# Decoder trunk with sparse and forgetting attention: later value products, and two steps of the compressed branch on GpSimd

## The chip, the cores and the metric

The kernel runs on one core of one Trainium2 chip (trn2). The metric is the device time of one execution in microseconds. Three executions of the kernel before gave 1334.62, 1334.76 and 1339.34 us, so the median is 1334.76 us. The engines are named as in the profile: PE is TensorE (PEld its weight loads), DVE is VectorE, ACT is ScalarE, POOL is GpSimd, and SP is SyncE, which here only starts DMAs.

## The reference

The input x is one sequence of 512 rows of 1024 float32 values. Two layers follow each other, each a token mixer and a gated MLP with a causal convolution of width 3, and each of the four sub-layers ends with x <- LayerNorm(alpha * x + y). Layer 0 mixes by a native sparse attention (NSA, 16 heads in 4 groups), layer 1 by a forgetting attention (FoX). Cut to what matters here:

```
def nsa_mixer(x, w_in, b_gate, pe, phik_w1, phik_b1, phik_w2, phiv_w1, phiv_b1, phiv_w2, w_o):
    proj = x @ w_in
    q, kc, vc, ks, vs, kw, vw, gl = jnp.split(proj, cuts, axis=-1)
    gates = jax.nn.sigmoid((gl + b_gate).astype(jnp.float32))
    q_rot, k_slc, k_win = apply_rope(q), apply_rope(ks), apply_rope(kw)
    k_cmp = compress(kv_heads(kc), pe, phik_w1, phik_b1, phik_w2)   # gelu(blocks @ w1 + b1) @ w2
    v_cmp = compress(kv_heads(vc), pe, phiv_w1, phiv_b1, phiv_w2)
    ...
    p_c = masked_softmax(q @ k_cmp, ...);        o_c = p_c @ v_cmp
    p_s = masked_softmax(q_rot @ k_sel, ...);    o_s = p_s @ v_sel
    p_w = masked_softmax(q_rot @ k_band, ...);   o_w = p_w @ v_band
    return (gate0 * o_c + gate1 * o_s + gate2 * o_w) @ w_o
```

With 512 rows and 8 blocks of 64, the selection of 16 blocks takes every block, so that the selected branch is a causal attention over all keys; the window is 512 wide, so that its branch sees the same positions. The compressed branch has 31 blocks.

## The kernel before

Every product of float32 matrices is made of three matmuls in fp32r: high part by high part, and the two mixed ones. A weight chunk is loaded by SP into `raw`, ACT writes its high part `wh` (`hi`, L665), POOL the rest `wl` (`lo` and `lo_part`, L516 and L566), and PE's `kstep` (L1048 to L1050) uses them. Each engine has a block of its own in `build_trunk` with its work in a fixed order written by hand; semaphores tie the blocks. Each engine carries out its instructions in this order, so an instruction that waits holds all that stand behind it.

The NSA part is a loop over 4 groups of 32 loops; loop v of group g is unit u = 32 g + v, 128 units in all. A head is 8 units: w = u mod 8, four query tiles in the selected branch and four in the window branch, and tile i = u mod 4 has (i + 1) * 128 keys. The chain of a unit runs through all engines: scores on PE (`nsa_scores`, L1202), maximum on DVE (`unit_max`, L1645), exponential on ACT (`unit_exp`, L767), inverse on DVE (`unit_inverse`, L1652), scaling by inverse and gate on POOL (`pool_scale`, L575), turn on PE (`turn`, L1232), high part on ACT (`unit_hi`, L774), low part on DVE (`unit_lo`, L1656), value product on PE (`nsa_pv`, L1245 to L1248, once for two units). PE's loop v issues the scores of u + 2, some k steps of projections (a table, `NSA_STEPS`), the value product of an earlier pair, and the turn of u. In group 3 eight products of the out projection stand in the loop (table `NSA_EARLY`).

Between the units run the projections of later heads ("items", n = 4 g + k: keys, values and two pairs of queries of a group). PE makes one k step of it per loop, ACT copies the result out (`item_copy`, L745 and L747), SP swaps its halves and moves queries (`item_moves`), POOL applies the rotation (`rope_cos` L535, `rope_sum` L542, `rope_lo` L552 and L559), ACT makes high parts (`item_hi`, L757 and L760), DVE does its share (`item_dve`, L1637). PE's first k step of the next item waits for `item_copy`, as both use one bank.

The compressed branch works once for two heads (index j = u // 16): `cmp_scores` on PE (L1210), `cmp_mask`, maximum and `cmp_difference` on DVE (L1678 to L1685), `cmp_exp` on ACT (L804), `cmp_sum`, `cmp_inverse`, `cmp_gate`, `cmp_scale` on DVE (L1690 to L1706), `cmp_turn` on PE (L1221). `csm` is its tile of 128x256, `cstat` holds its statistics. Its values come from the products with `w2v` (L1301) ahead of the loop.

The end of a sub-layer is `down_pe`: a first tile's products, then for each tile m of four the last k steps of `down_product` (L1353 to L1356). `tile_turn` (L1344) turns the normed tile 0 for the next projection, before tile 2's k steps. The last LayerNorm of the program has a hand-written order of its own (`last_tiles`, L1803 to L1837).

## Time and profile before

| | |
|---|---|
| median of 3 runs | 1334.76 us |
| the profiled execution's own time | 1334.78 us |
| its span | 1332.9 us |
| busy: PE, DVE, ACT, POOL | 1306.0, 595.9, 676.1, 645.9 us |
| start and prologue | 0 to 80 us |
| NSA groups 0, 1, 2, 3 | 80 to 133, to 192.6, to 252.2, to 308.5 us |
| out projection and MLP of layer 0 | 308.5 to 690 us |
| FoX layer's attention | 690 to 945 us |
| MLP of layer 1, tail | 945 to 1310 us, to the end |

The span is the time from the first to the last instruction that the profiler recorded; the execution's own time has 1.9 us more around it. Times in rows count from the span's start. In a row of the timeline the first number is the start, the second the length (of all instructions of the row together), and the bracket says how long the engine had been idle before it and what released it. PE's matmuls overlap, so a row's length is not the step from one to the next. The cut into stretches is by the lines that run in them. A stretch's row has its length and then the busy time of PE, PEld, DVE, ACT and POOL, the granted clock of PE, the DMA share and GB/s.

### The profile page before, as it was taken

The page shows a single profiled execution, that of the slowest core. Times are in us where ns is not written, and L with a number is a line of the kernel's source. Part 1 is how long each engine was busy: PE and PEld are TensorE (multiplying, and loading weights), DVE is VectorE, ACT ScalarE, POOL GpSimd, SP SyncE. Part 2 cuts the span into 40 slices and gives each one's busy share as a digit, 9 for nine tenths or more (in the row PEclk, how much of TensorE's full clock was granted, in tenths as well). Part 3 has the DMA queues.
Part 4 walks back from the last instruction along what each step waited for, and adds up shares of the span by engine and source line. Part 5 has one row for each costly group of instructions (what it writes and reads, how often), then busy time and mean ns, then how long its engine had stood idle before and what let it go on. Part 6 is the DMA issues. An engine that isn't in the chain of part 4 may idle for free.

```text
span 1332.9 us, 19849 instructions
## 1 busy us (share of the span) xinstructions
PE 1306.0 (98%) x6842; PEld 1103.9 (83%) x6842; DVE 595.9 (45%) x1415; ACT 676.1 (51%) x1263; POOL 645.9 (48%) x491
## 2 busy tenths in 40 slices
PE   9999999989999999999999999999999999999997
PEld 6888888878988888888889888888898888888886
DVE  4367778782544443330015555555444444341005
ACT  4467777773454444441215877676444444443212
POOL 3478676763254444444434455444435444445442
PEclk9999999999999999999999999999999999999999
DMA  9643232214233333324323412223433333333311
GB/s 300 140 95 89 66 86 65 72 56 159 64 111 95 94 94 95 100 91 148 102 80 97 105 49 75 72 65 111 134 89 111 94 95 98 104 96 134 102 64 63
DMA packets 174349, 131.97 MB, mean 99 GB/s; under 512 B 24560, under 2 KB 158308, under 8 KB 174276
## 3 DMA queue, kind: packets, MB, share of 16 engines
q1 hardware_dynamic: 173076, 130.43, 33.7%
q8 instruction: 43, 0.70, 0.2%
q10 hardware_dynamic: 1200, 0.59, 0.2%
q14 instruction: 30, 0.25, 0.1%
HBM read 117.14 MB, written 4.39 MB: 91 GB/s over the span
## 4 chain that ended last, share of the span: by engine, by line
PE 90%; DVE 3%; ACT 2%; POOL 2%; issue 2%; DMA 1%; SPq 0%; DVEq 0%; ACTq 0%; POOLq 0%
PE ps L1048 17%; PE ps L1049 16%; PE ps L1050 16%; PE ps L1353 7%; PE ps L1356 7%; PE ps L1354 7%; PE ps L1232 3%; PE ps L1246 2%; PE ps L1202 2%; PE ps L1409 2%; PE ps L1405 2%; PE ps L1404 2%; PE ps L1245 1%; PE ps L1344 1%; ACT prob L767 1%
## 5 line engine op out<-in xcount | busy, mean ns | idle before, releaser
L516 POOL TENSOR_TENSOR wl<-raw,wh 128x1024 fp32r<-128x1024 f32 x153 | 366.5, 2402 | 492.2 <-ACT wh L665 492.1
L1048 PE MATMUL ps<-xh,wh 128*128 128x512 f32 x952 | 375.2, 394 | 5.9 <-ACT qf L747 5.1
L1049 PE MATMUL ps<-xl,wh 128*128 128x512 f32 x952 | 371.2, 390 | 0.0
L1050 PE MATMUL ps<-xh,wl 128*128 128x512 f32 x952 | 371.0, 390 | 0.0
L665 ACT ACTIVATE wh<-raw 128x1024 fp32r<-128x1024 f32 x191 | 200.0, 1050 | 189.7 <-PE ps L1356 176.2
L1048 PEld LDWEIGHTS ps<-xh,wh 128*128 128x128 f32 x952 | 178.8, 188 | 41.7 <-ACT qf L747 6.0
L1050 PEld LDWEIGHTS ps<-xh,wl 128*128 128x128 f32 x952 | 178.7, 188 | 38.6
L1049 PEld LDWEIGHTS ps<-xl,wh 128*128 128x128 f32 x952 | 178.9, 188 | 32.7
L1883 DVE SCALAR_TENSOR_TENSOR work<-ps,conv,work 128x511 f32<-128x511 f32 x88 | 66.0, 750 | 221.1 <-ACT work L913 154.8
L1353 PE MATMUL ps<-wh,gh 128*128 128x512 f32 x344 | 134.0, 390 | 0.0
L1354 PE MATMUL ps<-wl,gh 128*128 128x512 f32 x344 | 133.8, 389 | 0.0
L767 ACT ACTIVATE prob<-prob,negmax 128x128 f32<-128x128 f32 x192 | 107.5, 560 | 41.8 <-DVE negmax L1645 39.9
L1645 DVE CUSTOM_DVE_ANT_0 prob<-ps,seen 128x128 f32<-128x128 f32 x192 | 93.3, 486 | 68.0 <-PE ps L1490 47.2
L1854 DVE SCALAR_TENSOR_TENSOR ps<-xt,ps 128x512 f32<-128x512 f32 x28 | 18.8, 711 | 232.6 <-PE ps L1356 232.6
L566 POOL TENSOR_TENSOR wl<-raw,wh 128x512 fp32r<-128x512 f32 (+2 forms) x92 | 103.7, 1127 | 20.6 <-ACT wh L665 18.6
L774 ACT ACTIVATE pth<-ps 128x128 fp32r<-128x128 f32 x192 | 82.5, 430 | 52.2 <-PE ps L1232 51.3
L575 POOL TENSOR_SCALAR prob<-prob,rinv,gate 128x128 f32<-128x128 f32 (+3 forms) x128 | 79.4, 620 | 55.1 <-DVE rinv L1652 53.5
L1356 PE MATMUL ps<-wh,gl 128*128 128x512 f32 x344 | 106.0, 389 | 0.0
L1656 DVE TENSOR_TENSOR ptl<-ps,pth 128x128 fp32r<-128x128 f32 x192 | 93.1, 485 | 8.4 <-ACT pth L774 7.1
L1232 PE MATMUL ps<-ident,prob 128*128 128x128 f32 x480 | 86.3, 278 | 2.6 <-POOL prob L575 1.6
L916 ACT ACTIVATE gh<-work 128x512 f32 (+1 forms) x44 | 27.8, 632 | 118.5 <-DVE work L1895 118.5
L1356 PEld LDWEIGHTS ps<-wh,gl 128*128 128x128 f32 x344 | 64.6, 188 | 13.5
(236 smaller groups left out, 1999.1 us busy)
## 6 DMA issues: line engine op xcount, KB each, us to landing
raw<-in_ffn_w_up SPq DMA_DIRECT2D x88, 512.0 KB, 3.8
raw<-in_ffn_w_down SPq DMA_DIRECT2D x44, 512.0 KB, 3.6
raw<-in_fox_w_in SPq DMA_DIRECT2D x24, 512.0 KB, 4.6
raw<-in_nsa_w_in SPq DMA_DIRECT2D x11, 512.0 KB, 4.6
xt<-in_x SPq DMA_DIRECT2D x8, 512.0 KB, 5.5
raw<-in_nsa_w_in SPq DMA_DIRECT2D x16, 256.0 KB, 3.7
qs<-work SPq DMA_DIRECT2D x32, 128.0 KB, 2.3
raw<-in_nsa_w_o SPq DMA_DIRECT2D x8, 512.0 KB, 3.6
```

The source lines that it names most:

```text
L516: nc.gpsimd.tensor_tensor(wl[:, slot, :, :], raw[:, slot, :, :], wh[:, slot, :, :].bitcast(F32), ALU.subtract).then_inc(s_wl, 1)
L566: last = nc.gpsimd.tensor_tensor(wl[:, slot, k0:k1, :], raw[:, slot, k0:k1, :], wh[:, slot, k0:k1, :].bitcast(F32), ALU.subtract)
L665: nc.scalar.activation(wh[:, slot, :, :], raw[:, slot, :, :], ACT.Copy).then_inc(s_wh, 1)
L767: nc.scalar.activation(prob[:, u % 3, 0:n], prob[:, u % 3, 0:n], ACT.Exp, bias=negmax[:, b:b + 1], scale=-1.0, accum_out=psumrow[:, b:b + ...
L1048: nc.tensor.matmul(o, ah, bh, start=start, stop=False)
L1049: nc.tensor.matmul(o, ah, bl, start=False, stop=False)
L1050: return nc.tensor.matmul(o, al, bh, start=False, stop=stop)
L1232: last = nc.tensor.transpose(ps[:, BT + u % 2, kt * P:(kt + 1) * P], prob[:, u % 3, kt * P:(kt + 1) * P], ident[:, :])
L1353: nc.tensor.matmul(ps[:, 2 * m + h, :], a_h, hi_w[:, cs], start=start, stop=False)
L1354: nc.tensor.matmul(ps[:, 2 * m + h, :], a_h, lo_w[:, cs], start=False, stop=False)
L1356: last = nc.tensor.matmul(ps[:, 2 * m + h, :], a_l, hi_w[:, h * 512:(h + 1) * 512], start=False, stop=stop)
L1645: nc.vector.tensor_tensor_reduce(out=prob[:, u % 3, 0:n], in0=ps[:, BS + u % 2, 0:n], in1=seen[:, SEQ - n:SEQ], scale=-1.0, scalar=3e38, o ...
```

## The change

1. The two half loads of the first weight chunk move from ACT's DMA queue to SP's: one behind the first quarter of x, one behind the third.
2. On PE the `w2v` products go ahead of the first two scores.
3. `cmp_difference` and `cmp_scale` (8 + 8 operations) move from DVE to POOL: behind `pool_scale` of loops u mod 16 = 13 and u mod 16 = 0.
4. In the NSA loop the value product of a pair comes one loop later (even loops instead of odd ones), with a new end and a new table `NSA_EARLY`. On ACT `item_copy` goes ahead of `unit_exp`, and the high part of a chunk two loops later. The rotation's three steps on POOL, the keys' high parts on ACT, `item_dve` on DVE and the moves on SP come earlier; the selected keys get a semaphore of their own, `s_skh`.
5. `tile_turn` comes one k step later.
6. FoX's inverse on DVE goes ahead of the maximum.
7. In the tail the mean is computed from both sums at once, the square of the half means' gap on ACT, and one output DMA starts from ACT.

```
-NSA_EARLY = {8: (0, 0), 11: (1, 0), 14: (2, 0), 17: (3, 0), 20: (0, 1), 23: (1, 1), 26: (2, 1), 29: (3, 1)}
+NSA_EARLY = {8: (0, 0), 11: (1, 0), 16: (2, 0), 20: (0, 1), 22: (1, 1), 24: (3, 0), 26: (2, 1), 29: (3, 1)}
+LOW_PARTS = {1: (0, 3), 4: (3, 6), 5: (6, KB)}
...
@@ sync @@
+                if q == 0:
+                    sp.dma_start(raw[:, 0, 0:4, :], first_chunk[:, 0:4, :]).then_inc(s_w0, 16)
+                if q == 2:
+                    sp.dma_start(raw[:, 0, 4:KB, :], first_chunk[:, 4:KB, :]).then_inc(s_raw[0], 16)
...
-                if n > 9:
-                    item_moves(n - 7)
+                if n > 8:
+                    item_moves(n - 6)
...
@@ gpsimd @@
+            def cmp_difference(j):
+                pool.wait_ge(s_cmax, j + 1)
+                nc.gpsimd.tensor_tensor(csm[:, :, :], csm[:, :, :], cstat[:, 0, :].unsqueeze(2).to_broadcast([P, QT * 2, CS]),
+                                        ALU.subtract).then_inc(s_cdf, 1)
+            def cmp_scale(j):
+                pool.wait_ge(s_cg, j + 1)
...
             pool_scale(0)
+            cmp_difference(0)
...
                         pool_scale(u + 1)
+                    if u % 16 == 0:
+                        cmp_scale(u // 16)
+                    if u % 16 == 13 and u + 4 < NSA_UNITS:
+                        cmp_difference(u // 16 + 1)
                     if 3 < n <= NSA_ITEMS and before[1] != 2:
                         if w == 0:
-                            rope_cos(*before)
-                        if w == 2:
                             rope_sum(*before)
-                        if w in ((3, 4) if before[1] == 0 else (3,)):
+                        if before[1] == 0 and w in (2, 3):
                             pool.wait_ge(s_pr, u + 2)
-                            rope_lo(*before, w - 3)
-                    if u in (1, 2, 3):
-                        lo_part(9, 3 * (u - 1), min(3 * u, KB))
-                    if u // 8 < NSA_ITEMS - 2 and w in (5, 6, 7):
-                        lo_part(u // 8 + 10, 3 * (w - 5), min(3 * (w - 4), KB))
+                            rope_lo(*before, w - 2)
+                        if before[1] and w == 2:
+                            pool.wait_ge(s_pr, u + 2)
+                            rope_lo(*before, 0)
+                    if n < NSA_ITEMS and n % 4 != 2 and w == 6:
+                        rope_cos(*divmod(n, 4))
+                    if u // 8 < NSA_ITEMS - 1 and w in LOW_PARTS:
+                        lo_part(u // 8 + 9, *LOW_PARTS[w])
...
@@ scalar @@
-            act.dma_start(raw[:, 0, 0:4, :], first_chunk[:, 0:4, :]).then_inc(s_w0, 16)
-            act.dma_start(raw[:, 0, 4:KB, :], first_chunk[:, 4:KB, :]).then_inc(s_raw[0], 16)
...
+                    if n < NSA_ITEMS and w == 5:
+
+                        item_copy(*divmod(n, 4))
                     if u + 2 < NSA_UNITS:
                         unit_exp(u + 2, (u + 2) % 4)
...
-                    if u // 8 < NSA_ITEMS - 2 and w == 4:
+                    if u // 8 < NSA_ITEMS - 2 and w == 6:
                         hi(u // 8 + 10, (u // 8 + 10) % R)
...
+            act.wait_ge(s_lt, 4)
+            nc.scalar.activation(gap_squared[:, :], negmean[:, 3:4], ACT.Square, bias=last_mean[:, 1:2]).then_inc(s_gq, 1)
...
@@ tensor @@
-                    if u == NSA_UNITS - 1:
-                        second_tile(C_WO0, oh, ol, NSA_UNITS, 0, (0, 1))
-                    if u % 2 and u >= 3:
-                        nsa_pv((u - 3) // 2)
+                    if u % 2 == 0 and u >= 4:
+                        nsa_pv((u - 4) // 2)
                     turn(u, v % 4)
...
-            second_tile(C_WO0, oh, ol, NSA_UNITS, 0, (2, 3))
+            nsa_pv(NSA_UNITS // 2 - 2)
+            second_tile(C_WO0, oh, ol, NSA_UNITS, 0, range(4))
             nsa_pv(NSA_UNITS // 2 - 1)
...
                 for m in range(QT):
-                    if m == 2 and turn_banks:
-                        tile_turn(n, 0, turn_banks[0])
                     for k in range(nk - R, nk):
+                        if m == 2 and k == nk - R + 1 and turn_banks:
+                            tile_turn(n, 0, turn_banks[0])
...
@@ vector @@
-                    if 3 < n <= NSA_ITEMS and n % 4 != 3 and w == 1:
+                    if 3 < n <= NSA_ITEMS and n % 4 != 3 and w == 0:
                         item_dve(*divmod(n - 1, 4))
...
-                nc.vector.tensor_scalar(last_mean[:, 1:2], zsum[:, 3, 1:2], -2.0 / D, None, ALU.mult).then_inc(s_lt, 1)
-                dve.wait_ge(s_lt, 3)
-                nc.vector.tensor_scalar(half_gap[:, :], last_mean[:, 0:1], last_mean[:, 1:2], 0.5, ALU.subtract, ALU.mult).then_inc(s_lt, 1)
-                nc.vector.tensor_scalar(negmean[:, 3:4], last_mean[:, 0:1], last_mean[:, 1:2], 0.5, ALU.add, ALU.mult).then_inc(s_lt, 1)
+                nc.vector.tensor_scalar(negmean[:, 3:4], zsum[:, 3, 0:1], zsum[:, 3, 1:2], -1.0 / D, ALU.add, ALU.mult).then_inc(s_lt, 1)
                 dve.wait_ge(s_lt, 4)
-                nc.vector.tensor_scalar(last_var[:, :], half_gap[:, :], half_gap[:, 0:1], None, ALU.mult).then_inc(s_lt, 1)
-                dve.wait_ge(s_lt, 6)
-                nc.vector.tensor_scalar(last_var[:, :], last_var[:, :], -1.0, first_var[:, 0:1], ALU.mult, ALU.add).then_inc(s_lt, 1)
                 half_scaled(3, 0)
+                dve.wait_ge(s_gq, 1)
+                nc.vector.tensor_scalar(last_var[:, :], gap_squared[:, :], -1.0, first_var[:, 0:1], ALU.mult, ALU.add).then_inc(s_lt, 1)
```

The `cmp_difference` and `cmp_scale` of the vector block are deleted with their calls.

ACT around loops 4 to 6 of the first head, where the first item after the prologue is copied out (`qf`), before:

```order
L767 ACTIVATE prob,psumrow<-prob,negmax 128x384
L774 ACTIVATE pth<-ps 128x128
L665 ACTIVATE wh<-raw 128x1024
L767 ACTIVATE prob,psumrow<-prob,negmax 128x512
L747 ACTIVATE qf<-ps 128x512
L774 ACTIVATE pth<-ps 128x2x128
L767 ACTIVATE prob,psumrow<-prob,negmax 128x128
```

and now:

```order
L791 ACTIVATE prob,psumrow<-prob,negmax 128x384
L798 ACTIVATE pth<-ps 128x128
L771 ACTIVATE qf<-ps 128x512
L791 ACTIVATE prob,psumrow<-prob,negmax 128x512
L798 ACTIVATE pth<-ps 128x2x128
L791 ACTIVATE prob,psumrow<-prob,negmax 128x128
L798 ACTIVATE pth<-ps 128x3x128
L692 ACTIVATE wh<-raw 128x1024
L791 ACTIVATE prob,psumrow<-prob,negmax 128x256
```

The copy stands ahead of the exponential of 512 columns instead of behind it, and the high part of a weight chunk behind three more steps.

POOL at the head that rotates keys (units 16 to 20), before:

```order
L535 TENSOR_TENSOR work<-work,cosT 128x512
L575 TENSOR_SCALAR prob<-prob,rinv,gate 128x384
L575 TENSOR_SCALAR prob<-prob,rinv,gate 128x512
L542 TENSOR_TENSOR work<-work 128x512
L575 TENSOR_SCALAR prob<-prob,rinv,gate 128x128
L559 TENSOR_TENSOR ks<-work,ks 64x512
L575 TENSOR_SCALAR prob<-prob,rinv,gate 128x256
L559 TENSOR_TENSOR kw<-work,kw 64x512
L575 TENSOR_SCALAR prob<-prob,rinv,gate 128x384
```

and now:

```order
L543 TENSOR_TENSOR work<-work,cosT 128x512
L586 TENSOR_SCALAR prob<-prob,rinv,gate 128x128
L586 TENSOR_SCALAR prob<-prob,rinv,gate 128x256
L599 TENSOR_TENSOR csm<-csm,cstat 128x256
L550 TENSOR_TENSOR work<-work 128x512
L586 TENSOR_SCALAR prob<-prob,rinv,gate 128x384
L577 TENSOR_TENSOR wl<-raw,wh 128x384
L586 TENSOR_SCALAR prob<-prob,rinv,gate 128x512
L570 TENSOR_TENSOR ks<-work,ks 64x512
L586 TENSOR_SCALAR prob<-prob,rinv,gate 128x128
L570 TENSOR_TENSOR kw<-work,kw 64x512
L586 TENSOR_SCALAR prob<-prob,rinv,gate 128x256
```

The compressed branch's scale (L599) stands in the queue between scalings, the rotation's sum right behind it, and the keys' low parts (`ks`, `kw`) come with the units one earlier.

PE at the end of the NSA loop, before:

```order
L1264 MATMUL ps<-pcs,vcs 128x512
L1232 MATMUL ps<-ident,prob 128x128 x5
L1048 MATMUL ps<-wh,oh 128x512
L1049 MATMUL ps<-wl,oh 128x512
L1050 MATMUL ps<-wh,ol 128x512
L1048 MATMUL ps<-wh,oh 128x512
L1049 MATMUL ps<-wl,oh 128x512
L1050 MATMUL ps<-wh,ol 128x512
L1246 MATMUL ps<-pth,vv 128x256
L1248 MATMUL ps<-ptl,vv 64x256
L1245 MATMUL ps<-ptl,vv 64x128
L1246 MATMUL ps<-pth,vv 128x128
```

and now:

```order
L1294 MATMUL ps<-pcs,vcs 128x512
L1262 MATMUL ps<-ident,prob 128x128 x7
L1276 MATMUL ps<-pth,vv 128x256
L1278 MATMUL ps<-ptl,vv 64x256
L1275 MATMUL ps<-ptl,vv 64x128
L1276 MATMUL ps<-pth,vv 128x128
L1078 MATMUL ps<-wh,oh 128x512
L1079 MATMUL ps<-wl,oh 128x512
L1080 MATMUL ps<-wh,ol 128x512
```

The turns of the last units follow each other, and the products of the out projection (`oh`) come behind a value product.

## Rows read from the trace of the kernel before

**Rows 1.** The page's first part: span, busy time and share of each engine

```profile
span 1332.9 us, 19849 instructions
...
PE 1306.0 (98%) x6842; PEld 1103.9 (83%) x6842; DVE 595.9 (45%) x1415; ACT 676.1 (51%) x1263; POOL 645.9 (48%) x491
```

**Rows 2.** The stretches of the four NSA groups: length, busy us of each engine (instructions)

```profile
80.00:133.00 53.00, 50.22 (x321) 43.35 (x320) 40.04 (x135) 41.49 (x108) 41.58 (x52) 1.00 0.36 86
133.00:192.60 59.60, 57.34 (x371) 50.09 (x370) 45.40 (x154) 46.01 (x120) 43.81 (x55) 1.00 0.31 76
192.60:252.20 59.60, 57.31 (x370) 50.05 (x369) 45.35 (x154) 46.03 (x120) 43.83 (x55) 1.00 0.29 76
252.20:308.50 56.30, 51.12 (x339) 43.55 (x338) 43.59 (x152) 41.23 (x114) 31.06 (x44) 1.00 0.15 43
```

**Rows 3.** The waits of PE over the whole span: releaser, us in total, times, longest

```profile
PE ps L1048 <- ACT qf L747: 5.1, 6, 1.2
PE ps L1246 <- DVE ptl L1656: 4.0, 6, 1.1
PE ps L1075 <- ACT wh L683: 1.8, 1, 1.8
PE ps L1232 <- POOL prob L575: 1.6, 4, 0.5
PE ps L1344 <- DVE xt L1871: 1.2, 3, 0.4
...
PE ps L1202 <- DMA qs<-work: 0.9, 1, 0.9
```

**Rows 4.** The timeline at 204 to 207.5 us, around the copy of a query pair

```profile
204.44 0.40 PE L1049 MATMUL ps<-xl,wh 128*128 128x512 f32 x1
...
204.67 0.39 PE L1050 MATMUL ps<-xh,wl 128*128 128x512 f32 x1
...
206.06 0.38 PE L1232 MATMUL ps<-ident,prob 128*128 128x128 f32 x2
...
206.19 0.42 PE L1202 MATMUL ps<-ks,qs 128*128 128x128 f32 x2
...
206.69 0.58 ACT L747 ACTIVATE qf<-ps 128x512 f32<-128x512 f32 x1
...
207.32 0.50 PE L1048 MATMUL ps<-xh,wh 128*128 128x512 f32 x1 [0.71 <-ACT qf L747]
```

**Rows 5.** The timeline of the start, ACT and PE

```profile
5.54 1.08 ACT L680 ACTIVATE xh<-ps 128x512 fp32r<-128x512 f32 x2 [1.85 <-PE ps L1065]
...
7.96 0.63 ACT L683 ACTIVATE wh<-raw 128x512 fp32r<-128x512 f32 x1 [1.33 <-DMA raw<-in_nsa_w_in]
...
8.64 0.50 PE L1075 MATMUL ps<-xh,wh 128*128 128x512 f32 x1 [1.83 <-ACT wh L683]
```

**Rows 6.** Groups of instructions by shape: busy us, mean ns of one | idle before

```profile
L566 POOL TENSOR_TENSOR wl<-raw,wh 128x256 fp32r<-128x256 f32 x15 | 11.1, 740 | 0.0
...
L1706 DVE TENSOR_TENSOR csm<-csm,cstat 128x256 f32<-128x256 f32 x8 | 3.9, 492 | 0.0
L1685 DVE TENSOR_TENSOR csm<-csm,cstat 128x256 f32<-128x256 f32 x8 | 3.5, 434 | 0.0
...
L1301 PE MATMUL ps<-w2v,ghid 128*31 128x64 f32 x16 | 1.1, 220 | 0.0
```

**Rows 7.** The timeline of POOL in a head that rotates keys

```profile
233.63 1.28 POOL L559 TENSOR_TENSOR ks<-work,ks 64x512 fp32r<-64x512 f32 x1 [2.44 <-ACT kw L760]
235.02 0.55 POOL L575 TENSOR_SCALAR prob<-prob,rinv,gate 128x256 f32<-128x256 f32 x1
```

**Rows 8.** The timeline at the turn of the first normed tile

```profile
334.07 1.09 PE L1344 MATMUL ps<-ident,xt 128*128 128x128 f32 x8 [0.41 <-DVE xt L1871]
```

**Rows 9.** The timeline of DVE in the tail

```profile
1326.08 0.21 DVE L1822 TENSOR_SCALAR squares<-negmean 128x1 f32<-128x1 f32 x1
...
1326.71 1.41 DVE L1792 SCALAR_TENSOR_TENSOR ps<-ps,negmean,work 128x512 f32<-128x512 f32 x2
```

More of the change, by code:

```diff
@@ L118, in build_trunk @@
         squares = sb("squares", [P, QT + 4])
-        half_gap, first_var, last_var, second_squares = [squares[:, c:c + 1] for c in range(QT, QT + 4)]
+        gap_squared, first_var, last_var, second_squares = [squares[:, c:c + 1] for c in range(QT, QT + 4)]
         std = sb("std", [P, QT])
@@ L383, in item_moves @@
                     move_queries(n - 1)
[L384 to L385 removed]
                 if n % 4 != 2:
                     swap_halves(n)
[L388 to L389 removed]
+                if n % 4 == 1:
+                    double_keys(n // 4)
             def load_item(n):
@@ L427, in load_out @@
                 for k in range(KB):
-                    if c0 == C_WO0 and k < 7:
-                        item_moves(NSA_ITEMS - 7 + k)
-                    if c0 == C_WO0 and k == 7:
+                    if c0 == C_WO0 and k < 6:
+                        item_moves(NSA_ITEMS - 6 + k)
+                    if c0 == C_WO0 and k == 6:
                         move_queries(NSA_ITEMS - 1)
@@ L501, in _ @@
                 m, half = n // 2, n % 2
+                if m == 2 and half:
+                    continue
                 if m == 2:
-                    sp.wait_ge(s_yp, half + 1)
+                    sp.wait_ge(s_yp, 1)
                 else:
@@ L747, in item_copy, with item_hi @@
                     nc.scalar.activation(qf[g % 2][:, k - 2, :], ps[:, BP, :], ACT.Copy, scale=SCALE).then_inc(s_pf, 1)
-            def item_hi(g, k):
+            def item_hi(g, k, keys=(0, 1)):
                 n, par, k = 4 * g + k, g % 2, KIND[k]
@@ L759, in item_hi @@
                     for h, rows in enumerate(halves):
-                        last = nc.scalar.activation((ks, kw)[h][par][rows, 0, :], rot1[rows, :], ACT.Copy)
-                    last.then_inc(s_ph, 1)
+                        if h in keys:
+                            nc.scalar.activation((ks, kw)[h][par][rows, 0, :], rot1[rows, :], ACT.Copy).then_inc((s_skh, s_ph)[h], 1)
             def unit_exp(u, i):
@@ L826, in _ @@
                         cmp_exp(u // 16 + 1)
-                    if n < NSA_ITEMS and w == 5:
-                        item_copy(*divmod(n, 4))
                     unit_hi(u, w % 4)
@@ L1042, in _ @@
             third_tile_by_inverse(1)
+            act.wait_ge(s_yp, 2)
+            act.dma_start(out[0, 2 * P:3 * P, 512:D], xt[:, 2, 512:D]).then_inc(s_out, 16)
         @block.tensor
@@ L1303, in _ @@
             last.then_inc(s_cmpo, 1)
+            pe.wait_ge(s_ge, 4)
+            nsa_scores(0)
+            nsa_scores(1)
+            values_turn(0, BO)
+            conv_turn(1, BT + 1)
             for g in range(GROUPS):
@@ L1756, in _ @@
                         cmp_mask(j)
-                    if w == 5 and following:
-                        cmp_difference(j)
                     if w == 6 and following:
```

43 lines of the change are left out of this document (17 added, 26 removed).

## The prediction

> **What bounds the kernel now.** The page's first part comes first: PE is busy 98% of a span of 1332.9 us, DVE, ScalarE and GpSimd (POOL) 45 to 51% [rows 1]. So only two things can move the time: less work on PE (the change takes none away) or fewer stops of PE. The stretches say where the stops are: PE is idle 2.78, 2.26, 2.29 and 5.18 us in the four groups of the sparse attention [rows 2]. The waits of PE say on what [rows 3]: 5.1 us for ScalarE's copies of the projected queries, 4.0 us for the low parts of the probabilities, 1.8 us once for the first weights, 1.6 us for GpSimd's scaling, 1.2 us before turns of a normed tile, 0.9 us for a DMA of the queries. A stop costs more than its idle: a product is shown 0.39 to 0.40 us long while the next one begins 0.23 us after it [rows 4], and that overlap of 0.16 us is missing at every stop. Each stop below is therefore its idle plus 0.16.
>
> **The sum, against the profiled execution's 1334.78 us** (the median of the runs is 1334.76, so nothing has to be carried over).
>
> *Start.* PE stands 1.83 us for ScalarE's high part of the first half chunk, which waited for the DMA; ScalarE had ended its two copies at 6.62 [rows 5]. If the half lands with the first quarter of x, wh begins at 6.62, takes 0.63, and PE starts near 7.3 instead of 8.64: **-1.3**, between -1.4 and 0 (SP's queue now carries the half between two quarters of x, which then land later; PE's turns of x wait for those).
>
> *w2v products ahead of the first scores.* The 16 products last about 1.1 us [rows 6] and would cover the DMA wait of 0.9 [rows 3]: -1.0. Against it GpSimd's new wait for the gated inverse at u = 0 holds its in-order queue, and the compressed turn comes two loops later. That chain (exponential, sum, inverse, gate, scale) shows in no row as a wait of PE now; I bound it by nothing and by the largest wait in a group with the largest for a scaling, 1.2 + 0.5 = 1.7 [rows 3], and take the middle, 0.9. Together **-0.1**, between -1.0 and +0.7.
>
> *Groups 0 to 2.* Idle is 7.3 us [rows 2]. Nine stops are long: six for query copies (5.1 us) and three for GpSimd's scaling in the heads that project keys (about 0.47 each, 1.4 together; the fourth of the row stands in group 3) [rows 3]. With 9 x 0.16 that is 8.8; the remaining 0.8 us of idle lies in small stops, which may lose up to 0.16 each. ScalarE's copy now goes ahead of the exponential. Today the product ends near 205.06, the copy begins at 206.69 and PE is released at 207.32, 0.71 us late [rows 4]. With the copy first, it begins when the product ends: 0.39 (the product's length) + 0.58 (the copy) + 0.05 (the gap from 207.27 to 207.32) is 1.02, of which PE covers 0.23 by the product's pitch and 0.39 by turns and scores (206.06 to 206.45). A loss of 0.40 (0.24 of it shown as idle) is left at each of nine copies: 3.6. In the keys head the scaling ends at 235.57 and PE turns right behind it, 0.47 late, since the in-order GpSimd had stood 2.44 us for ScalarE's keys [rows 3, 7]. The early release of the selected keys removes that, but the head gains a scale operation on GpSimd, 0.74 us by the two-input row of the same tile, where DVE took 0.49 and 0.43 [rows 6]. Between 0.62 (as now) and 1.36 (0.74 more) I take 0.9, as part of the 2.44 comes back: 2.7 for three heads. 8.8 - 3.6 - 2.7 = 2.5, and 0.5 for the small stops: **-3.0**, between -7 and +1.
>
> *Group 3.* Value products one loop later have their low parts ready: 4.0 + 6 x 0.16 = 5.0 gone [rows 3]. The later moves of the queries go with SP's moves one load earlier: up to -1.0, taken from the rest of the idle (5.18 - 4.0 = 1.2) [rows 2, 3]. But PE then runs ahead until it meets the next link of the same chain (scores, maximum, exponential, inverse, scaling, turn). At the end, turn(127) stands right behind turn(126), where six products of the out projection stood between, and the 512-wide units, whose exponential and scaling are longest, meet a loop with few projections in it. I count 1 for turn(127) and 2 for the wide units, so **-3.0**, between -6.0 (no new wait) and 0 (the chain takes all back).
>
> *Tile turns.* Three stops of 0.41 and less [rows 3, 8] end because the turn stands one k step later, behind six products (6 x 0.23 = 1.4 us): 1.2 + 3 x 0.16 = **-1.7**, between -1.7 and -1.0.
>
> *Tail.* The half scaling waits behind four small DVE operations; the second of these starts at 1326.08 and the scaling at 1326.71 [rows 9]. Now it follows the mean directly: **-0.6**, between -0.9 and -0.2; the square of the gap goes to ScalarE, beside it.
>
> *The rest.* FoX's inverse ahead of the maximum, the low parts for later chunks, DVE's 16 operations fewer: PE waits for DVE there in no long row; **-0.1**, between -0.5 and +0.5.
>
> Sum: -1.3 - 0.1 - 3.0 - 3.0 - 1.7 - 0.6 - 0.1 = -9.8, so **1325.0 us**. What covers the edits priced at nothing is PE's own work, and the DVE queue is two operations shorter per pair of heads. If the small stops were to grow, they would be late scalings, in the keys head first.
>
> **A rule against one step.** The row prices a two-input GpSimd operation on this tile at 0.740 against 0.492 and 0.434 on DVE, a factor of 1.5 to 1.7 [rows 6]. The Trainium skill (GPSIMD Engine Reference, 4.1 Engine selection) sends elementwise work on a tile to VectorE, as GpSimd is about twice as slow for two inputs; by it the scale would take 0.98, 0.24 more in each of three keys heads, and the sum would be 1325.7. It speaks against this part of the change; the trace agrees in sign and has a smaller factor.
>
> **Rivals.**
> 1. *The chain takes the gains back.* The waits of PE move from copies and low parts to scalings. For it: the keys head's scaling ends only just before its turn [rows 7], and in group 3 PE already outruns the low parts by up to 1.1 us [rows 3]. Against: a stop of PE at value products is at a later link of the chain than the turn, and outside the keys heads PE hardly ever waits for a scaling. Groups 0 to 2 then give 0 and group 3 -1.5: 1325.0 + 3.0 + 1.5 = **1329.5**.
> 2. *The first half chunk comes no sooner.* For it: the half waits for the same transfers of x, whichever queue names it; against: it now stands ahead of three quarters of x. The term is 0 and the time **1326.3**. The Trainium skill (DMA: Bandwidth & Descriptors, Issuing engines are not separate DMA queues) says that transfers started on different engines share the same 16 DMA engines and that only the issuing time differs. By that rule this rival holds; the trace so far shows only that the half landed 1.3 us after ScalarE was free [rows 5].
> 3. *Slower: GpSimd's in-order queue becomes the bound.* Each of the 16 moved operations waits for DVE (maximum or gate). While it waits, the next unit's scaling waits behind it, and PE's turn behind that. DVE ran them in its own order and held nobody. With a mean hold of 0.9 us (0.74 of work and little slack) it is 16 x 0.9 = 14.4, so 1325.0 + 14.4 = **1339.4**. It decides from a mean hold of 9.8 / 16 = 0.6 us on. Against: a head has 14.9 us (59.6 / 4), and GpSimd is busy 44 us of 59.6 in a group [rows 2], so outside the keys head it has slack to catch up.
> 4. *A larger gain.* The copies' stops vanish wholly and no new wait comes up in group 3: -3.6 - 2: **1319.4**.
>
> **How the numbers follow.** The forecast (1321 to 1328.5) gets 0.62, rival 1 0.20, rival 2 0.04, rival 3 0.07, rival 4 0.07. The likeliest time is 1325.0. The range runs from 1318.5 (rival 4 with a little of the bounds) to 1331.5 (rival 1 with 2 us of its own), leaving out rival 3 and the tails. A measurement of this kernel can tell about 0.5%, that is under 1328.1 or over 1341.4. Faster by that: 0.60 of the forecast, 0.03 of rival 1, 0.04, 0.07, together 0.74. Slower: the worse half of rival 3, 0.03. Within: 0.23.
>
> **What would show it.** PE's waits for the copies fall from 5.1 to about 2.2 over nine stops of 0.24; those for low parts at value products vanish; new waits at turns, in the keys heads (0.7 each) and from the middle of group 3; none before the tile turns; PE's first product near 7.3; the tail 0.6 shorter between its last product and the end. The first value to look at is PE's idle by group: I expect 1.6 in each of groups 0 to 2 and 2.6 in group 3. The forecast is wrong if a group idles more than before, and rival 3 is right if the idle stands before turns released by GpSimd in every second head, with a moved operation just ahead in its queue.

## The result and the profile after

The changed kernel takes **1331.44 us** (median of 12 runs, 1330.56 to 1332.72), the kernel before 1334.83 (12 runs): ratio 0.9975, interval 0.9967 to 0.9983. That is 3.4 us less, where 9.8 were forecast: the right sign, a third of the size. It lies above the forecast's own interval (1321 to 1328.5) and just inside the outer range (to 1331.5), whose end stood for rival 1 with 2 us of its own. The profiled execution took 1331.83 us with a span of 1330.0, 2.9 less than before.

The page's first part and the NSA stretches of the changed kernel (columns as in [rows 1] and [rows 2]):

```profile
span 1330.0 us, 19849 instructions
...
PE 1307.4 (98%) x6842; PEld 1104.8 (83%) x6842; DVE 590.6 (44%) x1397; ACT 672.5 (51%) x1264; POOL 650.4 (49%) x507
```

```profile
80.00:133.00 53.00, 51.38 (x331) 44.20 (x330) 38.96 (x136) 40.39 (x110) 42.64 (x54) 1.00 0.33 77
133.00:192.60 59.60, 57.97 (x373) 50.45 (x372) 43.79 (x153) 45.12 (x121) 45.90 (x59) 1.00 0.34 78
192.60:252.20 59.60, 57.87 (x371) 50.19 (x371) 43.67 (x153) 44.96 (x120) 46.09 (x59) 1.00 0.30 78
252.20:308.50 56.30, 49.70 (x329) 42.65 (x328) 40.68 (x142) 40.29 (x111) 33.38 (x47) 1.00 0.16 48
```

PE idles 1.62, 1.63 and 1.73 us in groups 0 to 2 (the forecast said 1.6), but 6.60 in group 3, where 2.6 were forecast and [rows 2] have 5.18. A group that idles more than before is the sign that the prediction itself named for being wrong. The waits of PE say on what it stops:

```profile
PE ps L1262 <- POOL prob L586: 4.3, 11, 1.1
PE ps L1262 <- DVE ptl L1686: 2.5, 6, 0.8
PE ps L1232 <- issue: 1.7, 1, 1.7
PE ps L1262 <- DVE negmax L1675: 1.7, 3, 0.6
PE ps L1078 <- ACT work L769: 1.2, 4, 0.3
...
PE ps L1078 <- ACT qf L771: 0.6, 2, 0.3
PE ps L1251 <- POOL csm L599: 0.4, 1, 0.4
PE ps L1105 <- ACT wh L707: 0.3, 1, 0.3
```

Against [rows 3]: no wait at a value product is left, and none before a tile turn. But turns (L1262) now wait 4.3 + 2.5 + 1.7 us, where they waited 1.6, and the scores of the last query pair (L1232 in this kernel, "issue") 1.7 us in one stop. The row "DVE negmax" is a scaling too: the turn at 115.24 starts behind a GpSimd scaling that ends at 115.19; three such stops stand in the keys heads (the heads in which keys are rotated). Of the 11 stops in the first row, six stand before turns of unit 3 of a head in groups 0 to 2, with 0.25 us of idle each, and five in group 3.

Aligned by the same instructions in each trace, the time between marks goes as follows. The marks are the start of a unit's first turn (turn(0), turn(96)), the second tile turn of layer 0's first LayerNorm, the start of the last product, and the end of the span. The rows of groups 0 to 2 and of group 3 are used for the experiments too (us):

| | before | after | forecast of the difference | measured |
|---|---|---|---|---|
| start to turn(0) | 77.06 | 76.24 | -2.3 | -0.8 |
| turn(0) to turn(96), groups 0 to 2 | 178.60 | 177.43 | -2.1 | -1.2 |
| turn(96) to second tile turn, group 3 | 87.55 | 88.03 | -3.6 | +0.5 |
| from there to the last product | 981.46 | 980.46 | -1.2 | -1.0 |
| last product to the end | 8.27 | 7.85 | -0.6 | -0.4 |

Group 3 alone misses by 4.1 us, the start by 1.5. (The stretches above are cut at fixed times. Between the marks the idle of groups 0 to 2 fell by 2.0 us, from 7.3 to 5.3, and the time by only 1.2.)

### The profile page after: what moved, and what is told of

It is laid out like the page before. It is cut to its first block, busy times and chain, and to the rows that moved or that the text cites. A ratio compares the mean times of both kernels' runs of the same rounds, so it can differ in the third digit from the quotient of the medians.

```text
span 1330.0 us, 19849 instructions
## 1 busy us (share of the span) xinstructions
PE 1307.4 (98%) x6842; PEld 1104.8 (83%) x6842; DVE 590.6 (44%) x1397; ACT 672.5 (51%) x1264; POOL 650.4 (49%) x507
## 4 chain that ended last, share of the span: by engine, by line
PE 86%; DVE 4%; ACT 3%; issue 3%; POOL 2%; DMA 1%; SPq 0%; POOLq 0%; ACTq 0%; DVEq 0%
PE ps L1078 16%; PE ps L1080 15%; PE ps L1079 15%; PE ps L1383 8%; PE ps L1384 8%; PE ps L1386 8%; PE ps L1262 3%; PE ps L1439 2%; PE ps L1435 2%; PE ps L1434 2%; PE ps L1276 2%; DVE prob L1675 2%; ACT prob L791 1%; PE ps L1232 1%; PE ps L1275 1%
## 5 line engine op out<-in xcount | busy, mean ns | idle before, releaser
L1262 PE MATMUL ps<-ident,prob 128*128 128x128 f32 x480 | 87.3, 280 | 8.9 <-POOL prob L586 4.3
L1262 PEld LDWEIGHTS ps<-ident,prob 128*128 128x128 f32 x480 | 57.9, 140 | 30.2 <-POOL prob L586 17.5
```

The source lines that it names most:

```text
L1262: last = nc.tensor.transpose(ps[:, BT + u % 2, kt * P:(kt + 1) * P], prob[:, u % 3, kt * P:(kt + 1) * P], ident[:, :])
```

## The experiments

"Span" is that of the profiled execution; medians are of 4 to 11 runs. All experiments start from the changed kernel unless the text says otherwise. Not undone by themselves were the new table `NSA_EARLY`, the later tile turn, FoX's order and the tail.

**1. The value products back at odd loops.**

```
-                    if u % 2 == 0 and u >= 4:
-                        nsa_pv((u - 4) // 2)
+                    if u == NSA_UNITS - 1:
+                        second_tile(C_WO0, oh, ol, NSA_UNITS, 0, (0, 1))
+                    if u % 2 and u >= 3:
+                        nsa_pv((u - 3) // 2)
...
-            nsa_pv(NSA_UNITS // 2 - 2)
-            second_tile(C_WO0, oh, ol, NSA_UNITS, 0, range(4))
+            second_tile(C_WO0, oh, ol, NSA_UNITS, 0, (2, 3))
```

> The changed kernel with its value products back at odd loops, one loop earlier, and the old end of the loop (the table of early products stays as changed). Chain theory: in group 3 PE waits for the chain of a unit (scores, maximum, exponential, inverse, scaling, turn, low part), whatever comes first in its queue, so the waits move back from turns to value products and group 3 keeps its length within 0.7 us; time 1331.0 to 1332.3. Rival (the later value products gained their 5 us and other parts lost it again): group 3 is 3 us or more longer, time 1334.5 or more.

Measured: **1324.87 us** (ratio to before 0.9926, 0.9913 to 0.9940). Both theories are wrong: undoing this part gains 6.6 us. Groups 0 to 2 take 171.25 us (177.43 in the changed kernel), group 3 takes 86.93 (88.03). Two later kernels (`warm_10` of experiment 8 and `values_later_group3` of experiment 6) run the same program in groups 0 to 2 and take 172.27 and 172.30, so the gain there is 5.1 to 6.2 us. The waits of PE:

```profile
PE ps L1276 <- DVE ptl L1687: 2.9, 6, 0.9
PE ps L1262 <- POOL prob L586: 2.3, 5, 1.1
...
PE ps L1232 <- issue: 0.8, 1, 0.8
```

No wait for a copy (qf, work) is in its longest ones. The timeline around a copy shows the reason. First the changed kernel, PE and ACT:

```profile
143.88 0.39 PE L1080 MATMUL ps<-xh,wl 128*128 128x512 f32 x1
144.11 0.38 PE L1262 MATMUL ps<-ident,prob 128*128 128x128 f32 x2
144.25 0.42 PE L1232 MATMUL ps<-ks,qs 128*128 128x128 f32 x2
144.31 0.60 ACT L771 ACTIVATE qf<-ps 128x512 f32<-128x512 f32 x1 [0.16 <-PE ps L1080]
...
144.96 0.50 PE L1078 MATMUL ps<-xh,wh 128*128 128x512 f32 x1 [0.29 <-ACT qf L771]
```

then the same place with the value products at odd loops:

```profile
142.35 0.39 PE L1080 MATMUL ps<-xh,wl 128*128 128x512 f32 x1
142.58 0.28 PE L1276 MATMUL ps<-pth,vv 128*128 128x256 f32 x1
...
142.78 0.60 ACT L771 ACTIVATE qf<-ps 128x512 f32<-128x512 f32 x1
...
143.45 0.45 PE L1294 MATMUL ps<-pcs,vcs 128*128 128x512 f32 x1
143.73 0.38 PE L1262 MATMUL ps<-ident,prob 128*128 128x128 f32 x2
143.87 0.42 PE L1232 MATMUL ps<-ks,qs 128*128 128x128 f32 x2
144.13 0.44 PE L1078 MATMUL ps<-xh,wh 128*128 128x512 f32 x1
```

The value product fills 142.58 to 143.73, between the projection's last product (w = 5) and the next one's first (w = 6), and the copy is over at 143.38. One loop later it stands behind that first product, and PE waits 0.29 us for the copy. This became the **cover theory**. Cover is work that PE has to do anyway and that runs while something else gets ready. At odd loops a value product stands ahead of the turns of tiles 1 and 3 (tile 3 has the widest scaling) and hides the scaling and the copy; at even loops it hides little.

**2. The cover given back by place, not by time.** The value product of w = 6 ahead of its loop's k step; then, in a second kernel, those of w = 0 and 4 back one loop as well:

```
+                    if v % 8 == 6:
+                        nsa_pv((u - 4) // 2)
                     for s in range(*NSA_STEPS[v]):
...
-                    if u % 2 == 0 and u >= 4:
+                    if u % 2 == 0 and u >= 4 and v % 8 != 6:
```

and the second kernel, with the same first lines:

```
-                    if u % 2 == 0 and u >= 4:
+                    if v % 8 == 2 and u >= 4:
                         nsa_pv((u - 4) // 2)
+                    if v % 4 == 3 and u >= 3:
+                        nsa_pv((u - 3) // 2)
```

> The changed kernel, with the one value product of w = 6 in each head put ahead of the k step of its loop instead of behind it; nothing else. Cover theory: the later value products cost their time because the value product of w = 5 had stood between a projection's last product and the next one's first, hiding ScalarE's copy (1.0 us with its start). With it back between them the six stops of 0.46 + 0.11 us at that k step go: 3.4 us, time 1328.0; the stops before turns of unit 3 (0.40 each, six of them) stay, since no value product stands ahead of those turns. Rival (PE is bound by the chain anyway and the stops only move): time within 1 us of 1331.4.

> The changed kernel with half of its value products at other places: those of w = 4 and w = 0 back one loop earlier, ahead of the turn of unit 3 (w = 3 and w = 7), those of w = 6 ahead of their loop's k step; those of w = 2 stay one loop later. Cover theory: the copy's stops stay away (as in cover_copies, 1329.0) and the six stops of 0.4 us before turns of unit 3, the longest scaling, go as well: 2.4 us less, time 1326.6, with 0.3 to 0.7 us left in each keys head. Rival (PE would meet the same scalings elsewhere): within 1 us of 1329.0.

Measured: 1328.98 us (0.9956, 0.9943 to 0.9970) and 1328.85 (0.9952, 0.9938 to 0.9965). The first confirms the copies: no stop for one in the NSA loop is left, and 2.5 us come back of 3.4 expected, while three more short stops (0.15 to 0.31 us) come up before turns. The second is a miss, and its rival (within 1 us of 1329.0) holds: the stops before turns of unit 3 are gone, but the first scores of the next query pair, at w = 6 of the odd heads, now stop six times with 0.19 to 0.58 us of idle. In its waits "L1232 <- issue" went to 3.4 us in 7. PE reaches these scores earlier than in the first kernel, and `nsa_scores` waits there for the moved queries. At odd loops the value product of w = 5 stands ahead of them too, so it hides more than the copy, and cover given back at one place was missed at another.

**3. Value products later as the only change to the kernel before.**

> The kernel before with the value products one loop later and the changed end of the loop, and no other part. Cover theory: each of the copies loses about 1.1 us of cover (stops of 0.7 to 1.2 us become 1.8 to 2.3), six to nine times, and unit 3 stops 0.4 us at its turn; group 3 stays as it is. Time 1334.7 + 7 to 12, so 1342 to 1347. Forecast's reading (low parts late were the loss): group 3 is 4 us shorter and the time is 1330 to 1332.

Measured: **1351.9 us** (1.0130, 1.0114 to 1.0145). The sign is the cover theory's, the size is larger:

```profile
PE ps L1048 <- ACT qf L747: 8.2, 6, 2.3
PE ps L1202 <- issue: 6.6, 7, 1.8
PE ps L1232 <- POOL prob L575: 6.2, 6, 1.4
```

Three of the six copies lose about the expected cover: they stop 2.33, 1.66 and 1.66 us, where they stopped 1.17, 0.69 and 0.71. In the keys heads the loss stands one step ahead, at the turn (1.41 us instead of 0.47), and the copy behind it stops 0.87 as before. The places are in part others than expected. No stop came up before turns of unit 3 in groups 0 to 2. The first scores of each pair, whose queries have not moved yet, stop six times for 0.8 us and once for 1.8, and group 3, which was to stay as it is, took 89.86 us instead of 87.55.

The clock falls as well. Around one of the keys heads, and in windows of this kernel (last columns: granted clock, DMA share, GB/s):

```profile
183.12 0.44 PE L1232 MATMUL ps<-ident,prob 128*128 128x128 f32 x2 [1.41 <-POOL prob L575]
...
184.60 0.60 PE L1048 MATMUL ps<-xh,wh 128*128 128x512 f32 x1 [0.87 <-ACT qf L747]
185.00 0.63 PE L1049 MATMUL ps<-xl,wh 128*128 128x512 f32 x1
185.43 0.63 PE L1050 MATMUL ps<-xh,wl 128*128 128x512 f32 x1
```

```profile
180.00:184.00 4.00, 2.32 (x15) 1.61 (x12) 2.57 (x8) 3.96 (x10) 2.68 (x3) 1.00 0.00 0
...
184.90:188.20 3.30, 3.30 (x14) 2.82 (x13) 0.50 (x2) 0.30 (x2) 3.30 (x5) 0.50 0.68 168
```

PE was busy 2.32 of 4 us; from 184.90 to 188.20 the granted clock is 0.50, which is the level of 1.2 GHz. The product that begins at 185.00 is followed by the next 0.43 us later, where 0.23 is usual [rows 4]. The trace has four such stretches (89.3 to 92.6, this one, 249.8 to 253.0, 294.1 to 297.4). At half the clock they cost half their length, 6.6 us by this estimate; without them the loss of 17 us would be about 10.5, within the 7 to 12 expected.

**4. The copy ahead of the exponential as the only change to the kernel before.**

> The kernel before with ScalarE's copy of a projected item ahead of the exponential of its loop, and no other part. With the value product of w = 5 as cover the stops for copies vanish wholly (5.1 us of idle and 6 x 0.16): time 1328.7, groups 0 to 2 shorter by 2 us each. Rival (the exponential now comes 0.6 us late and holds its own chain, a scaling and a turn later): 1331.5 or more, with new stops before turns released by GpSimd.

Measured: 1333.38 us (0.9988, 0.9979 to 0.9997), on the rival's side: 1.4 us gained of 6.1. The copies' waits fall to 0.15 us in the three keys heads and to less elsewhere, but turns wait 4.6 us for scalings in seven stops (1.6 in four, [rows 3]), three of them new, of 0.73 us idle, in the keys heads. The granted clock is also 0.50 once, from 176.7 to 180.0, behind three stops of 0.48, 0.15 and 0.73 us; that costs 1.6 us of the profiled execution by the same estimate. What the early copy earns together with the early rotation alone was not tried.

**5. The rotation's steps, the keys' parts, SP's moves and the chunk's high and low parts back.** The copy stays ahead of the exponential.

> The changed kernel with the rotation's steps, the keys' high parts, SP's moves and the chunk's high and low parts where they stood before; the copy of a projected item stays ahead of the exponential. If the rotation's sum, now at w = 0, is what holds GpSimd's scalings (it waits 1.2 us for DVE there): the six stops of 0.4 us before turns of unit 3 of a head go and the time falls by 1 to 2.4 us. Rival (the earlier steps are needed for the queries): PE's wait for the moved queries in group 3 grows above 1.9 us, and keys heads stop longer; the time rises by 1 us or more.

Measured: **1341.6 us** (1.0046, 1.0033 to 1.0060); the rival is right. Waits of PE:

```profile
PE ps L1231 <- issue: 7.0, 7, 2.0
PE ps L1261 <- POOL prob L588: 5.5, 7, 1.0
PE ps L1077 <- ACT qf L772: 5.4, 6, 1.1
```

Seven stops stand at the scores of a pair: the queries are late. The clock takes part again: it is 0.50 from 119.1 to 122.4 and from 286.3 to 293.0, which is 5.0 us by the estimate above. Four of the five executions have a mean clock of 0.995 and take 1341.6 to 1343.6 us; the fifth, at 0.999, takes 1338.4, still 7 above the changed kernel.

The six stops before turns of unit 3 are gone here, as the first reading expected, so the early rotation does cost them, in the changed kernel like this (POOL, with PE's turn of unit 3):

```profile
92.33 1.29 POOL L550 TENSOR_TENSOR work<-work 128x512 f32<-128x512 f32 x1 [1.22 <-DVE work L1667]
...
95.23 0.77 POOL L586 TENSOR_SCALAR prob<-prob,rinv,gate 128x512 f32<-128x512 f32 x1
...
96.05 0.44 PE L1262 MATMUL ps<-ident,prob 128*128 128x128 f32 x2 [0.25 <-POOL prob L586]
```

GpSimd waits 1.22 us for DVE's product with the sine, and the scalings behind it are late. To see if that wait could go, the sum and what follows it were put one loop later, on top of experiment 1:

```
-                        if w == 0:
+                        if w == 1:
                             rope_sum(*before)
...
```

> undo_values (1324.9) with the rotation's sum one loop later on GpSimd, so that it no longer waits about 1.2 us for DVE ahead of a scaling, and the high and low parts behind it one loop later as well. If that wait is what holds the scalings: the 1.3 us stop in group 3 and the 0.47 us ones in two heads go, 1323.0. Rival (the queries then come too late for the next pair's scores): stops of about 1 us at the scores of a pair, 1327 or more.

Measured: 1326.25 us (0.9930, 0.9916 to 0.9944), 1.4 above experiment 1: neither expectation. The stop in group 3 shrinks from 1.28 to 0.92 us (idle plus 0.16), but those of the keys heads grow from 0.47 to between 0.9 and 1.2. The ratios of the two kernels overlap, so the place at w = 0 is the better one by the traces only.

**6. Group 3 alone.** Odd value products in groups 0 to 2, even ones in group 3:

```
+                    if u % 2 and 3 <= u < 96:
+                        nsa_pv((u - 3) // 2)
+                    if u % 2 == 0 and u >= 98:
+                        nsa_pv((u - 4) // 2)
```

> The changed kernel with odd value products in groups 0 to 2 and even (later) ones in group 3 alone, so that it differs from undo_values (1324.9) in group 3 only. If later value products cost there too, as the two traces suggest (group 3 to the first tile turn 1.1 us longer): 1325.5 to 1326.5. The forecast's step on group 3 (5.0 us of waits for low parts gone, 3 back): 1322 to 1323.

Measured: 1326.42 us (0.9931, 0.9917 to 0.9945), and group 3 takes 88.09 us, as in the changed kernel (88.03) and the first of experiment 2 (87.96). In the kernels that differ from it here in the value products and their end of the loop alone it takes 86.93 and 86.96 (experiment 1, `warm_10`). (Groups 0 to 2, the same program as in experiment 1, take 172.30 against its 171.25, so one execution's figure for them is good to about 1 us.) Waits of PE, nearly those of the changed kernel in this group:

```profile
PE ps L1262 <- POOL prob L586: 4.4, 11, 1.1
PE ps L1262 <- DVE ptl L1688: 2.4, 5, 0.8
PE ps L1232 <- issue: 1.7, 1, 1.7
```

The waits for low parts at value products did not go. In experiment 1 group 3 has 2.9 us of them, 1.1 at one scaling and 0.8 at the scores of the last pair. Here it has 2.1 us for low parts at turns (`turn` needs the low part of the unit two before it, in the same bank), 2.8 in five stops for scalings, and 1.7 at the scores. Rival 1's mechanism holds here: the unit's chain sets the pace. The later value product adds 1.1 us to it by the marks (1.6 by the medians).

**7. The compressed branch's operations back on DVE**, on the changed kernel, on experiment 1, and the scaling alone on experiment 1. Each edit is the deletion of the function from the gpsimd block and of its call, and its old place in the vector block:

```
-                    if u % 16 == 0:
-                        cmp_scale(u // 16)
-                    if u % 16 == 13 and u + 4 < NSA_UNITS:
-                        cmp_difference(u // 16 + 1)
```

> The changed kernel with the compressed branch's differences and scalings back on DVE. If GpSimd's in-order queue pays for them: the stop of 0.5 us before the compressed turn at loop 1 goes, the three stops of 0.7 us before turns in the keys heads shrink to 0.2 or less, 2 us in all, time 1329.4. Rival (GpSimd had room, DVE has not): the time stays within 0.4 us of 1331.4 or rises by up to 1 us as DVE's maxima come 0.9 us later.

> Value products back at odd loops (as in undo_values, 1324.9) and the compressed branch's differences and scalings back on DVE. GpSimd pays for them: the 0.5 us at the compressed turn and the three stops of 0.47 us in keys heads go or shrink, 1.0 to 1.9 us, time 1323.0 to 1323.9. Rival (DVE pays as much): 1324.5 to 1325.5.

> undo_values (1324.9) with the compressed branch's scaling alone back on DVE; the difference stays on GpSimd. If it is the scaling on GpSimd that costs (it stands in the keys head and ahead of the compressed turn): as good as with both back, 1323.6 to 1324.2, the keys heads' stops 0.35 instead of 0.47 us and none before the compressed turn. If the difference costs: 1324.9.

Measured: 1331.11 us (0.9973, 0.9962 to 0.9983) against 1331.44; 1323.93 (0.9920, 0.9906 to 0.9933) and 1325.39 (0.9926, 0.9912 to 0.9939) against 1324.87. None of the three can be told from its base. In the traces the stop of 0.5 us before the compressed turn goes with both operations back. The keys heads' stops do not shrink on the changed kernel (0.55 us of idle as before); in the second kernel they go from 0.47 to 0.37 (idle plus 0.16), with a further one beside each. One place is the same in all three: the stop at the scores of the last query pair. It is 1.68 us of idle in the changed kernel and 1.12 with both operations back, 0.76 in experiment 1 and 0.17 with both or with the scaling alone back, and group 3 is 0.6 us shorter each time (87.47 against 88.03; 86.31 and 86.31 against 86.93). By the spans this part of the change costs 0.3 to 0.7 us in the first two; the third has a span 0.5 longer than experiment 1's, within what groups 0 to 2 vary by.

The trace of the changed kernel also has the moved operations' own length:

```profile
L599 POOL TENSOR_TENSOR csm<-csm,cstat 128x256 f32<-128x256 f32 x8 | 4.9, 617 | 2.1 <-DVE cstat L1726 2.1
L594 POOL TENSOR_TENSOR csm<-csm,cstat 128x256 f32<-128x256 f32 x8 | 4.9, 616 | 0.0
```

They take 0.62 us each, not the 0.74 of the row that priced them, and GpSimd stood idle before one of the 16 only, the first scaling, for 2.1 us.

**8. The start.** The two half loads back on ScalarE's queue; the w2v products behind the scores; and, on experiment 1, `keep_warm(10, BP)` for `keep_warm(8, BP)`.

> The changed kernel with the two half loads of the first chunk back on ScalarE's queue. If their place on SP's queue gained what the trace shows at the first product (8.64 to 8.22 us): that product comes 0.4 us later again and the time is 0.4 us longer. Rival (the later landing of the first quarter of x, 5.22 against 4.88 us, cancels it): PE's first turn of x comes 0.3 us earlier, at the faster pace of before, and the time at the first NSA turn stays within 0.2 us.

> The changed kernel with the w2v products behind the first scores again. The wait for the DMA of the queries (0.9 us and 0.16) comes back at the first scores, and the stop of 0.5 us before the compressed turn stays or shrinks, since the values come 1 us later anyway: the first NSA turn 1.0 us later, time 0.5 to 1.0 us longer, 1331.9 to 1332.4. Rival (queries now move in time by themselves): no difference.

> undo_values (1324.9) with ten warm-up matmuls at the start instead of eight, so that PE has no gap of 0.5 us before the first quarter of x lands. If that gap keeps the turns of x at the slower pace (0.21 us a turn instead of 0.105): eight turns in 1.1 instead of 1.8 us, the first product at 7.6 instead of 8.3, time 0.5 us shorter. Rival (the pace in the first 8 us differs from run to run on its own): no difference that can be told.

Measured: 1331.28 us (0.9972, 0.9963 to 0.9981), 1331.51 (0.9974, 0.9963 to 0.9984) and 1324.7 (0.9917, 0.9903 to 0.9930): none differs from its base, so no gain of the moved loads or of the w2v order shows in the medians. The traces say more. The changed kernel:

```profile
5.22 1.79 PE L1095 MATMUL ps<-ident,xt 128*128 128x128 f32 x8 [0.60 <-DMA xt<-in_x]
...
7.54 0.62 ACT L707 ACTIVATE wh<-raw 128x512 fp32r<-128x512 f32 x1
...
8.22 0.50 PE L1105 MATMUL ps<-xh,wh 128*128 128x512 f32 x1 [0.34 <-ACT wh L707]
```

and the kernel with w2v undone, the same program up to here:

```profile
5.28 1.06 PE L1095 MATMUL ps<-ident,xt 128*128 128x128 f32 x8 [1.02 <-DMA xt<-in_x]
...
7.60 0.50 PE L1105 MATMUL ps<-xh,wh 128*128 128x512 f32 x1 [0.39 <-ACT wh L707]
```

The half chunk has landed when ScalarE is free: the move works. But x lands 0.3 us later (4.88 to 4.95 us in the four executions with the loads on ScalarE's queue, 5.15 to 5.70 in the twelve with them on SP's), and the turns of x run in some executions at half the pace. Over all profiled executions, the first product comes at 8.57 to 8.73 us with the loads on ScalarE's queue (four kernels) and at 7.55 to 8.81 with them on SP's (twelve). Without the w2v products ahead, turn(0) comes 0.4 us later though the first product is 0.6 us earlier, so they are worth 1.0 there by this pair. Over all executions the way from the first product to turn(0) is 68.4 to 69.0 us in the four without them ahead, and 68.0 to 68.2 in ten of the twelve with them (69.0 and 68.7 in the two others), so 0.4 to 1.0 is as far as the traces go. The compressed turn does not stop without them, and 0.7 is gone by turn(8).

## Why the prediction was right or wrong

- **Start.** The term was -1.3 and measured -0.4 in the profiled execution; -0.6 to -1.1 in those with the quick pace. The mechanism was right (rival 2's is refuted: the half is there in time), the size was not: the later landing of x was named as a bound, and it ate 0.3; the slow turns of x ate up to 0.9 in some executions. In the medians rival 2's number, no gain, is what shows: 1331.28 us with the loads on ScalarE's queue, 1331.44 with them on SP's. Trainium skill (DMA: Bandwidth & Descriptors, Issuing engines are not separate DMA queues): starting transfers on several engines saves only the time of issuing them. The traces do not agree for the landing: the first half was issued at 1.22 us on ScalarE's queue and at 1.24 on SP's, and it came too late on the first and in time on the second, with x 0.3 us later.
- **w2v.** The term was -1.0 and +0.9. Measured are 0.4 to 1.0 gained at turn(0), and 0.7 lost again by turn(8), a stop of 0.5 at the compressed turn among it.
- **Groups 0 to 2.** Forecast -2.1 with the 0.9 of the term before, measured -1.2. PE's idle came out as forecast in sum, by luck, for the stops are others. The copies stop six times, five for 0.45 us and one for 0.28, not nine times for 0.40; the keys head stops 0.72 us (0.9 forecast). Both cost less than their terms. But the sum had no term for the six stops of 0.40 us before turns of unit 3, 2.4 us in all: it counted what covers the copy at the new place and never what the value product had covered at the old one. So the move, taken as a gain in group 3 and as free here, costs these groups 5.1 to 6.2 us. Without it they gain 6.3 to 7.3 us against the kernel before (experiments 1 and 6), of which the early copy alone gives 2.1 (experiment 4).
- **Group 3.** The step that failed is "value products one loop later have their low parts ready: 5.0 gone", with 3 coming back, so -2.0: measured alone it is +1.1 to +1.6 us (experiment 6). The wait moved to the turn and to the scalings, links of the same chain. The step on the queries failed too: -1.0 was forecast, and the stop at the scores grew from 0.84 to 1.68 us:

```profile
279.86 0.41 PE L1202 MATMUL ps<-ks,qs 128*128 128x128 f32 x2 [0.84 <-issue]
```

```profile
277.42 0.41 PE L1232 MATMUL ps<-ks,qs 128*128 128x128 f32 x2 [1.68 <-issue]
```

  The earlier moves alone would have brought most of it: 0.17 us are left with the value products at odd loops and the scaling on DVE. The scaling on GpSimd adds 0.6 to that, the later value products 0.9. Through which queue the scaling reaches this stop, the runs do not show. So of the 4.1 us by which the row misses, the marks put 3.1 down to the value products, whose 1.1 us hold the 0.9 at the scores, and about 0.9 to the queries, 0.6 of it by the scaling on GpSimd. What the new table `NSA_EARLY` does was not tried.
- **Tile turns, FoX.** No row is left of the three stops before tile turns. From one second tile turn to the next the time falls by 0.65 us (0.57 forecast for the stop), and by 0.4 over the stretch with the FoX layer. There the stop of 0.71 us before a turn at 744 us gives way to one of 0.19, but 0.4 us are lost again before the last turns, at 909 to 915 us. So the layer, with its new order of inverse and maximum, took 0.2 us where 0.1 was to be gained.
- **Tail.** -0.4 instead of -0.6. The mean's chain is shorter, and the chain of work that ended last is now another, tile 2's on ScalarE and GpSimd. Of its last pieces:

```profile
1322.29 0.79 ACT xt L1057
...
1323.15 1.26 POOL xt L673
...
1325.62 1.30 POOLq L80
```

- **The rule against GpSimd.** Trainium skill (GPSIMD Engine Reference, 4.1 Engine selection): DVE for such operations, as GpSimd is about twice as slow for two inputs. This case agrees in direction: 0.62 us against 0.49 and 0.43, factors of 1.25 and 1.4, and 0.6 us in group 3. In the medians the differences (0.3 and 0.9 us for, 0.5 against) lie inside the intervals.
- Rival 1 (1329.5) came nearest, with its mechanism shown in group 3; in groups 0 to 2 the cause was lost cover. Rival 3 is refuted in its size: a moved operation holds GpSimd for 0.62 us, with idle time ahead of one only, and what PE pays for all 16 is the 0.5 us at the first compressed turn, 0.6 at the scores of the last query pair and part of the keys heads' stops.

Best version of these runs: the changed kernel with its value products at odd loops (1324.87 us, 0.74% below before); with the compressed operations on DVE as well it is 1323.93, which the runs cannot tell from it.

## What to carry to other kernels

A group of instructions that an in-order engine runs anyway is cover for whatever its neighbours wait for. Before moving it because its own wait looks long, list what becomes adjacent where it stood: here a wait of 4.0 us in one group, which did not even go away, was exchanged for 5 to 6 us in the three others. A wait at the last link of a chain that bounds a stretch only moves to the link before it. And the parts of a change should be tried apart: all but one of them earned 9.9 us together here, and the one gave two thirds of that back.

## What the runs showed of the hardware

- Stops can cost clock. Behind two stops of 1.41 and 0.87 us close together the granted clock fell to 0.50, the level of 1.2 GHz, with steps of 0.43 instead of 0.23 us (experiment 3). It is not certain: the same pair of stops stands at 120.3 and 121.7 us in that trace, and the clock stays at 1.00 behind it. In experiment 4 three stops of 0.48, 0.15 and 0.73 us were enough once, and not in two other heads with the same stops.
- At the start, the same eight turns of x took 1.06, 1.45, 1.56, 1.79 or 1.94 us in 16 executions. The granted clock's column stands at 1.00 there, but the trace's first record of the clock begins only at 3.7 to 9.8 us, and the pace changes exactly with it. Where the record begins ahead of the turns (4.15 us in the kernel before) they are 0.11 us apart and take 1.06 us. Where it begins behind them (9.05 in `sum_later`) they are 0.21 apart and take 1.94. In `copy_first_alone` it begins at 5.97, and the step changes at the turn that starts at 6.00; in the changed kernel at 6.74, with the eighth turn. So the slow turns ran at the lower level. When the clock rises differs between executions of programs that are equal up to there, with eight warm-up products or with ten; why is open.
- The queue in which a transfer stands can matter more than its time of issue: the half load issued at 1.22 us on ScalarE's queue let ScalarE wait until 7.96 us [rows 5], and the one issued at 1.24 on SP's queue was there at 7.54 at the latest.
